# Another order of steps in the mixer phase: closes behind their value products, swap and peak further ahead

## The chip, the cores and the metric

The kernel runs on one NeuronCore of a Trainium2 chip. A core has a matrix engine (TensorE, PE in the profile), a vector engine (VectorE, DVE), a scalar engine (ScalarE, ACT), a general engine (GpSimd, POOL) and a queue engine that issues transfers (SyncE, SP). Each engine runs its own list of instructions in order; they meet through semaphores. Matrix products go to PSUM banks and are read from there by VectorE or ScalarE. The metric is the device time of one execution in microseconds; lower is better.

## The reference

One layer of a hybrid decoder: an RMS norm, one input projection, two mixers side by side, an output projection and a final norm, for a new sequence of 2048 tokens and for eight decoding sequences of four tokens.

```
qkv_raw, z_a, a_in, b_in, qkv_b, z_b = split(einsum('bld,de->ble', rmsnorm(x), w_in))
# mixer 1: gated delta rule, 4 heads of 128, in chunks
v_new = u_c - w_c @ S
o_c   = q_c @ S + a_c @ v_new
S     = S * gl + k_c^T @ v_new
# mixer 2: 8 heads of 64; windows (128, step 1), (512, step 4), (2048, step 16)
p = exp(s - rowmax(s));  num = p @ v;  den = sum(p)
o_b = merge over the three windows (num / den) * silu(z_b)
y = x + concat(rmsnorm(o_a) * silu(z_a), o_b) @ w_out
```

Both mixers run over the 2048 tokens of the prompt. The order of work within them is what the change touches; nothing that is computed changes.

## The kernel before

The kernel has four phases, one after the other, with a barrier between them: the projection (0 to about 800 us), the mixers, the decoding sequences, the output projection. The change touches the mixers' loop alone, from about 938 to 1480 us.

That loop runs over the 8 window heads h = 0 to 7. Beside window head h it walks through two chunks of 128 tokens of the delta rule (all four delta heads at once), c = 2h and 2h + 1, called chunk 0 and chunk 1 of the head (u in the code). While head h is normalized and multiplied with its values, the scores of head h + 1 are already computed. All engines follow one list of steps, made once by `head_order` (line 865), and each engine takes out of it what it has to do. There are three lists: `OPENING` for head 0, `BODY[0]` for heads 1 to 6 (heads 2 to 5 in a hardware loop over pairs of heads), `BODY[1]` for head 7, which has no next head.

The steps of the window mixer, for the 18 units k of a head:

- "exp g": ScalarE takes exponentials in place (L1577, sc_near or sc_class), with the row maxima `ntop` as bias. The first waits for the peak of its head.
- "turn k": TensorE transposes (L1461), ScalarE copies out (L1584).
- "mix m": TensorE multiplies with the values (L1483) into one of two banks `o_ps`. It comes two units behind its turn.
- "near b": ScalarE empties a bank of the near part (L1591).
- "close r", r = 0 to 3: VectorE adds a bank of the strided part to `ot` (L1749), GpSimd multiplies with the gate (L1301). Closes 0 and 1 come after mix 12, closes 2 and 3 after mix 17. Mix 13 waits for close 0, mix 15 for close 1.
- "score q": TensorE (L1424, L1425 or L1430, L1431) into one of two banks `s_ps`, VectorE masks, copies and takes maxima (L1693 or L1699), for the next head. Score q waits until score q - 2 is read.
- "spread" (VectorE L1710), "swap" (TensorE L1439), "peak" (VectorE L1719 to L1728): they bring together the maxima of the next head, one behind the other.

The delta rule's steps are in `DELTA_ORDER`. "cross" and "double" are the inverse by doubling (TensorE L1354, L1363, L1364; VectorE L1647, L1653, L1655). Then, for each chunk: "ks" (TensorE L1373, VectorE L1660, GpSimd L1269), "qs" (TensorE L1381, ScalarE L1555), "solve" (TensorE L1387, VectorE L1667, GpSimd L1273), "av" (TensorE L1398, VectorE L1672, then ScalarE's squares L1561), "su" (TensorE L1392, VectorE L1678, the new state), "grow" (GpSimd L1259), "norm" (GpSimd L1283 to L1292), "turn_o" (TensorE L1403, VectorE L1681, then a store). "rest" does nothing. The turn_o of chunk 1 stands in the next head as "carry".

The two lists are woven by numbers. `add(c, step)` appends a step of the window mixer with a cost c, and after each step as many delta steps are appended as the share of the cost spent so far calls for. So a cost does not move its own step, but every delta step around it.

Of the kernel before, what the change touches and what calls it, by code (L numbers as in the profile page):

```python
# [819 lines left out]
LAG = 2  # L820
CUTS = 3
UNITS = 18
# [42 lines left out]
def head_order(more, opening=False):  # L865

    order, cost = [("exp", 0)], [0 if opening else 18]

    def add(c, *step):
        order.append(step)
        cost.append(c)

    for k in range(UNITS + LAG):
        if opening and k == FIRST_DELTA:
            cost = [0] * len(cost)
        if opening and 0 < k <= SUBS:
            for row in range(2 * k - 1, min(2 * k + 1, BASE)):
                add(0, "sub", row)  # L880
        if opening and k == SUBS:
            add(0, "flip")
        if k < UNITS:
            add(4, "turn", k)
            if k in FIRST and k != FIRST[-1]:
                add(0, "exp", FIRST.index(k) + 1)
            if more:
                for q in range(UNITS):
                    if k == (LATEST[q] if q >= 8 else FIRST_NEAR + q // 2 if opening else LATEST[q] + q % 2):
                        add(5, "score", q)  # L890
        if more and k == UNITS:
            add(10, "spread")
        if k >= LAG:
            m = k - LAG
            add(8, "mix", m)
            if m < 8 and m % 2:
                add(0, "near", m // 2)
            if more and m == UNITS - LAG:
                add(10, "swap")
            if more and m == UNITS - 1:  # L900
                add(10, "peak")
            if m in (12, 17):
                for r in (0, 1) if m == 12 else (2, 3):
                    add(0, "close", r)

    delta = [("delta",) + s for s in DELTA_ORDER if (more or s[0] != "grow") and not (opening and s[0] == "carry")]
    woven, spent, given = [], 0, 0
    for step, c in zip(order, cost):
        woven.append(step)
        spent += c  # L910
        upto = len(delta) * spent // sum(cost)
        woven += delta[given:upto]
        given = upto
    return woven
# [89 lines left out]
def mixers(nc, env, D):  # L1004

    with ExitStack() as ctx:
# [49 lines left out]
        delta_stored = sem("delta_stored")  # L1056
        S_CREDIT, T_CREDIT, C_CREDIT = 2, UNITS, 4
        BODY = [head_order(True), head_order(False)]
        OPENING = head_order(True, True)
        PAIRS = SW_HEADS // 2  # L1060
        block = ctx.enter_context(nc.Block())
# [1634 lines left out]
```

How the kernel before makes its waits and increments, by code:

```python
def at_least(eng, sem, n):  # L83
    if n > 0:
        eng.wait_ge(sem, n)
# [99 lines left out]
        @block.sync  # L186
# [9 lines left out]
            def load_w(t):  # L196
                j, y = divmod(t, NK)
                sp.wait_ge(w_lo_done, NJ + t - 1 if t else 2)
                load_columns(P * j + COLS[y], w_raw[:, (t + 1) % 2], w_loaded[(t + 1) % 2])
# [1 line left out]
            def load_x(n):  # L201
                if n >= XS:
                    sp.wait_ge(xT_done, 2 * (n - XS) + 2)
                if n < NT:
                    sp.dma_start(x_slot[n % XS], D.x[P * n:P * n + P, :]).then_inc(x_loaded[n % XS], 16)
                else:
                    sp.dma_start(x_slot[n % XS][0:NS, :], D.x_sample).then_inc(x_loaded[n % XS], 16)
# [1 line left out]
            def store_rows(n):  # L209
                sp.wait_ge(t_out, n + 1)
                sp.dma_start(D.new_v[P * n:P * n + P, :], stage[:, n % 2, :]).then_inc(stage_stored[n % 2], 16)
            load_x(0)
            sp.dma_start(g_row[:], D.norm_g.unsqueeze(0).to_broadcast([P, D_MODEL])).then_inc(g_in_row, 16)
            load_wv(0)
            load_wv(1)
            load_x(1)
            load_wv(2)
            load_wv(3)
            load_columns(O_AB, ab_raw, ab_in)
            sp.wait_ge(ab_lo_done, 1)
            load_x(2)
            load_x(3)
            load_w(0)
# [11 lines left out]
            for n in range(NT - 4, NT):  # L236
                store_rows(n)
            sp.wait_ge(v_sam_out, 1)
            for b in range(DEC_BATCH):
# [117 lines left out]
        @block.tensor  # L357
        def _(pe):
            pe.wait_ge(ident_done, 1)
```

## Time and profile before

| | |
|---|---|
| median of 3 runs | 1913.91 us (1909.18 to 1929.31) |
| profiled execution | 1917.42 us, its span 1915.7 us |
| TensorE busy in the span | 1731.0 us (90%) |
| VectorE, ScalarE, GpSimd busy | 830.4, 640.2, 370.9 us (43%, 33%, 19%) |
| one head in the steady loop | about 66 us |
| mean granted clock of TensorE | 0.942 |

A timeline row reads: start in us, length in us, engine, line, operation, output and inputs with their shapes, how many instructions the row merges, and in brackets how long the engine stood idle before it and what released it. PE rows are matrix products, PEld the loads of their stationary operand, which come just ahead of them. A table by stage gives, for a stretch start:end, its length, the busy time and the number of instructions of PE, PEld, VectorE, ScalarE and GpSimd, the granted clock of TensorE as a share of 2.4 GHz, the share of the transfer engines and GB/s.

### The profile page before, as it was taken

To read this page: it belongs to the slowest core of one execution; us is meant where nothing else is said; L and a number is where in the kernel's file an instruction comes from. 1 tells how busy PE (TensorE), PEld (TensorE's weight loads), DVE (VectorE), ACT (ScalarE), POOL (GpSimd) and SP (SyncE) were. 2 spreads that over 40 slices of the span, in tenths; PEclk is the share of its full clock that TensorE was granted. 3 is DMA by queue.
4 is the path that set the end of the run, shared out by engine and by line. 5 is a ranking of instruction groups with operands and counts; after the bars stand their busy time and mean duration, and the time that the engine had idled before them with its cause. 6 is when DMAs were issued, how large, how long until landed. Compare 5 with 4: busy or idle time off the path is not lost. (4 is left out here: it accounts for less than half of the span.)

```text
span 1915.7 us, 27681 instructions
## 1 busy us (share of the span) xinstructions
PE 1731.0 (90%) x9686; PEld 1420.9 (74%) x9686; DVE 830.4 (43%) x1913; ACT 640.2 (33%) x1550; POOL 370.9 (19%) x372
## 2 busy tenths in 40 slices
PE   5999999999999999977799899899988578889896
PEld 5998878888888888865688778778876546667674
DVE  3435413522351153127854544444442565445552
ACT  4534312421231132111425445444534223333331
POOL 0000000000000010026132422342243333423321
PEclk9999999999999999989799999999989569899998
DMA  5424677776566877769857457645430486465650
GB/s 171 121 67 100 167 232 217 146 180 236 145 177 203 216 160 154 237 212 290 225 132 194 121 124 158 163 114 122 133 111 15 147 235 190 150 169 171 187 180 27
DMA packets 228267, 311.30 MB, mean 162 GB/s; under 512 B 62973, under 2 KB 176509, under 8 KB 218669
## 3 DMA queue, kind: packets, MB, share of 16 engines
q1 hardware_dynamic: 223540, 301.35, 58.6%
q10 hardware_dynamic: 4608, 8.39, 1.3%
q8 instruction: 72, 1.18, 0.3%
q14 instruction: 47, 0.38, 0.1%
HBM read 229.10 MB, written 147.56 MB: 197 GB/s over the span
## 5 line engine op out<-in xcount | busy, mean ns | idle before, releaser
L399 PE MATMUL pj<-hT_hi,w_hi 128*128 128x512 f32 x896 | 362.5, 405 | 1.8 <-DVE raw L652 1.8
L400 PE MATMUL pj<-hT_lo,w_hi 128*128 128x512 f32 x896 | 355.2, 396 | 0.0
L401 PE MATMUL pj<-hT_hi,w_lo 128*128 128x512 f32 x896 | 354.8, 396 | 0.0
L401 PEld LDWEIGHTS pj<-hT_hi,w_lo 128*128 128x128 f32 x896 | 168.8, 188 | 41.0
L399 PEld LDWEIGHTS pj<-hT_hi,w_hi 128*128 128x128 f32 x896 | 168.9, 188 | 39.8 <-issue 2.1
L400 PEld LDWEIGHTS pj<-hT_lo,w_hi 128*128 128x128 f32 x896 | 169.2, 189 | 37.0
L1483 PE MATMUL o_ps<-pt,vt 128*65 128x256 f32 (+3 forms) x560 | 150.3, 391 | 10.7 <-DVE ot L1749 6.6
L1584 ACT ACTIVATE pt<-pt_ps 128x512 f32<-128x512 f32 x144 | 84.9, 590 | 153.6 <-PE pt_ps L1461 153.5
L2360 PE MATMUL y_bank<-wo_hi,mh 128*128 128x512 f32 (+1 forms) x272 | 114.9, 422 | 6.8 <-POOL ml L2345 4.6
L2361 PE MATMUL y_bank<-wo_lo,mh 128*128 128x512 f32 (+1 forms) x272 | 112.5, 414 | 0.0
L2362 PE MATMUL y_bank<-wo_hi,ml 128*128 128x512 f32 (+1 forms) x272 | 112.3, 413 | 0.0
L614 DVE SCALAR_TENSOR_TENSOR acc<-raw,conv_wt,acc 128x512 f32<-128x512 f32 x144 | 108.3, 752 | 5.1
L1483 PEld LDWEIGHTS o_ps<-pt,vt 128*65 128x65 f32 x560 | 73.0, 142 | 37.6 <-issue 25.8
L603 DVE TENSOR_TENSOR w_lo<-w_raw,w_hi 128x1024 fp32r<-128x1024 f32 x28 | 34.3, 1225 | 121.2 <-ACT w_hi L477 121.0
L744 DVE TENSOR_TENSOR lo<-pj,hi 128x512 fp32r<-128x512 f32 x32 | 22.1, 691 | 141.0 <-ACT hi L572 134.9
L560 ACT ACTIVATE sil<-acc 128x512 f32<-128x512 f32 x48 | 30.4, 633 | 140.8 <-DVE acc L614 140.8
L563 ACT ACTIVATE xr<-pj 128x512 f32<-128x512 f32 x32 | 19.1, 598 | 168.4 <-PE pj L401 104.7
L750 DVE COPY xr<-tp 128x512 f32<-128x512 f32 x64 | 43.9, 686 | 71.1 <-PE tp L419 43.1
L1699 DVE CUSTOM_DVE_ANT_0 sc_class<-s_ps,near_and_class_tab 128x512 f32<-128x512 f32 (+3 forms) x128 | 57.9, 488 | 30.2 <-PE s_ps L1431 18.2
L1430 PE MATMUL s_ps<-kh,qs 128*128 128x512 f32 (+3 forms) x128 | 57.9, 452 | 13.9 <-DVE top L1699 10.8
L2360 PEld LDWEIGHTS y_bank<-wo_hi,mh 128*128 128x128 f32 (+1 forms) x272 | 53.0, 195 | 22.3 <-POOL ml L2345 4.7
L1364 PE MATMUL d_ps<-tri,cross 128*128 128x64 f32 x384 | 67.5, 279 | 0.0
(453 smaller groups left out, 3505.6 us busy)
## 6 DMA issues: line engine op xcount, KB each, us to landing
out_dram<-in_cache_k_win_dram SPq DMA_DIRECT2D x56, 584.0 KB, 8.4
out_dram<-in_cache_v_win_dram SPq DMA_DIRECT2D x56, 584.0 KB, 8.6
w_raw<-in_w_in_dram SPq DMA_DIRECT2D x31, 512.0 KB, 12.9
kq_all<-sil SPq DMA_DIRECT2D x32, 256.0 KB, 6.1
wqk<-hi SPq DMA_DIRECT2D x32, 256.0 KB, 5.8
wqk<-lo SPq DMA_DIRECT2D x32, 256.0 KB, 5.6
sc_class<-kq_all SPq DMA_DIRECT2D x16, 512.0 KB, 7.1
qs<-wqk SPq DMA_DIRECT2D x16, 512.0 KB, 7.4
```

Source lines behind the costliest of these rows:

```text
L399: pe.matmul(out, w_hi[s][:, k, :], hT_hi[:, k, cols], start=(k == 0), stop=False)
L400: pe.matmul(out, w_hi[s][:, k, :], hT_lo[:, k, cols], start=False, stop=False)
L401: mm = pe.matmul(out, w_lo[s][:, k, :], hT_hi[:, k, cols], start=False, stop=(k == KT - 1))
L614: dve.scalar_tensor_tensor(out=a, in0=x(r), scalar=w(r), in1=a, op0=ALU.mult, op1=ALU.add).then_inc(chain if r < CONV_W - 1 else conv_done, 1)
L1364: mm = pe.matmul(d_ps[u][:, 256 + 64 * n:256 + 64 * n + 64], x[:, n, :], blocks(tt[u], l, 1)[:, n], start=True, stop=True)
L1430: pe.matmul(out[:, at:at + w], in_tokens(qs[e][:])[:, r, b], by_step(kh[e][:])[:, r, 0:b + 1], start=True, stop=False)
L1483: mm = pe.matmul(o_ps[g % 2][0:HD + 1, P * first:P * first + w], vt[:, n, :], pt[:, k % CUTS, at:at + w], start=opened, stop=False, skip_g ...
L1584: act.activation(pt[:, k % CUTS, 0:w], pt_ps[k % 2][:, 0:w], ACT.Copy).then_inc(S["turned_out"], 1)
L1699: ins = dve.tensor_tensor_reduce(sc_class[:, r, class_at(b):class_at(b + 1)], s_ps[k % 2][:, at:at + w], E.class_tab[:, CHUNK - w:], SCALE ...
L2360: pe.matmul(y_ps[0:rows, :], mh[:, u, k, 0:rows], w_hi[:, k, cs], start=(k == 0), stop=False)
L2361: pe.matmul(y_ps[0:rows, :], mh[:, u, k, 0:rows], w_lo[:, k, cs], start=False, stop=False)
L2362: mm = pe.matmul(y_ps[0:rows, :], ml[:, u, k, 0:rows], w_hi[:, k, cs], start=False, stop=(k == KT - 1))
```

## The change

```diff
@@ -889,19 +889,19 @@ def head_order
         if more and k == UNITS:
-            add(10, "spread")
+            add(0, "spread")
         if k >= LAG:
             m = k - LAG
-            add(8, "mix", m)
+            folds = more and m == UNITS - LAG
+            add(0 if m == 12 or folds else 18 if m == 17 else 8, "mix", m)
             if m < 8 and m % 2:
                 add(0, "near", m // 2)
-            if more and m == UNITS - LAG:
-                add(10, "swap")
-            if more and m == UNITS - 1:
-                add(10, "peak")
+            if folds:
+                add(0, "swap")
+                add(26, "peak")
             if m in (12, 17):
                 for r in (0, 1) if m == 12 else (2, 3):
-                    add(0, "close", r)
+                    add(4 if m == 12 else 0, "close", r)
```

The peak moves from behind mix 17 to behind the swap, which stays behind mix 16. With other costs at mix 12, mix 16 and mix 17, the closes, the spread, the swap and the peak, the delta steps fall at other places of the list, in all three lists.

In heads 1 to 6, TensorE near mix 12 (L1483): L1373 is the key product of chunk 1.

```order
 L1461 MATMUL pt_ps<-ident,sc_class 128x128 x4
+L1373 MATMUL d_ps<-d_state,kq 128x128 x4
 L1483 MATMUL o_ps<-pt,vt 65x256 x2
-L1373 MATMUL d_ps<-d_state,kq 128x128 x4
 L1461 MATMUL pt_ps<-ident,sc_class 128x128 x4
```

The key product of chunk 1 now comes ahead of mix 12 instead of behind it.

In the same heads, TensorE at scores 13 to 15 (L1430 and L1431; score 15 is the one of 384 and 128 columns): L1403 transposes the output of chunk 0.

```order
 L1430 MATMUL s_ps<-kh,qs 128x512
 L1431 MATMUL s_ps<-kl,qs 128x512
+L1403 MATMUL d_ps<-ident,d_oo 128x128 x4
 L1430 MATMUL s_ps<-kh,qs 128x384
 L1431 MATMUL s_ps<-kl,qs 128x384
 L1430 MATMUL s_ps<-kh,qs 128x128
 L1431 MATMUL s_ps<-kl,qs 128x128
-L1403 MATMUL d_ps<-ident,d_oo 128x128 x4
```

The transposes now come ahead of score 15 instead of behind it.

At the end of the same heads, VectorE, before the change (L1710 spread, L1678 state, L1672 output of chunk 1, L1719 to L1728 peak, L1749 closes):

```order
L1710 TENSOR_TENSOR wide<-top,part 128x64 x2
L1678 TENSOR_TENSOR d_state<-d_ps,d_sg 128x512
L1672 TENSOR_TENSOR d_oo<-d_ps,four 128x512
L1719 TENSOR_TENSOR wide<-s_ps,part 128x64 x2
L1722 TENSOR_REDUCE topx<-wide 128x32
L1725 TENSOR_TENSOR ntop<-top,topx 128x16 x2
L1728 TENSOR_SCALAR ntop<-ntop 128x32
L1749 TENSOR_TENSOR ot<-o_ps,ot 65x4x128 x2
```

And of the change:

```order
L1678 TENSOR_TENSOR d_state<-d_ps,d_sg 128x512
L1710 TENSOR_TENSOR wide<-top,part 128x64 x2
L1719 TENSOR_TENSOR wide<-s_ps,part 128x64 x2
L1722 TENSOR_REDUCE topx<-wide 128x32
L1725 TENSOR_TENSOR ntop<-top,topx 128x16 x2
L1728 TENSOR_SCALAR ntop<-ntop 128x32
L1672 TENSOR_TENSOR d_oo<-d_ps,four 128x512
L1749 TENSOR_TENSOR ot<-o_ps,ot 65x4x128 x2
```

The state now comes ahead of the spread, and the peak ahead of the output of chunk 1. On TensorE the swap (L1439) moves ahead of the product L1398 that this output is read from.

In head 7, whose list has no scores, swap or peak, chunk 1's last steps move back: the product L1398 stands behind mix 17 instead of between mix 15 and mix 16, and on GpSimd close 0 stands ahead of the norm of chunk 0 instead of behind it. In heads 1 to 6 ScalarE's and GpSimd's order does not change.

## Rows read from the trace of the kernel before

**Rows 1.** Table by stage, one steady head; columns as told under the profile.

```profile
1086.00:1152.00 66.00, 60.30 (x428) 53.17 (x428) 30.88 (x108) 30.74 (x80) 21.36 (x25) 0.99 0.60 145
```

**Rows 2.** Waits of TensorE in the mixers: us in total, times, longest.

```profile
PE pt_ps L1461 <- ACT sc_near L1577: 11.3, 7, 3.0
...
PE o_ps L1483 <- DVE ot L1749: 6.6, 4, 1.7
```

**Rows 3.** Timeline of head 5 around the first close, columns as told above.

```profile
1329.71 0.68 PEld L1483 LDWEIGHTS o_ps<-pt,vt 128*65 128x65 f32 x4
...
1331.95 1.13 DVE L1660 SCALAR_TENSOR_TENSOR four<-d_ps,negc,vtok 128x128 f32<-128x128 f32 x4 [2.84 <-PE d_ps L1373]
...
1333.00 1.27 DVE L1749 TENSOR_TENSOR ot<-o_ps,ot 65x512 f32<-65x512 f32 x2
1333.75 3.02 POOL L1301 TENSOR_TENSOR zb<-ot,zb 64x512 f32<-64x512 f32 x2 [3.43 <-DVE ot L1749]
...
1333.82 1.04 PE L1483 MATMUL o_ps<-pt,vt 128*65 128x512 f32 x2 [1.65 <-DVE ot L1749]
```

**Rows 4.** The same timeline at scores 15 and 17.

```profile
1338.92 1.04 POOL L1292 TENSOR_TENSOR d_oo<-d_oo,ors 128x512 f32<-128x512 f32 x1
...
1339.12 0.54 PE L1430 MATMUL s_ps<-kh,qs 128*128 128x384 f32 x1 [0.56 <-DVE top L1699]
...
1340.05 0.42 PEld L1403 LDWEIGHTS d_ps<-ident,d_oo 128*128 128x128 f32 x4
...
1341.43 0.46 PE L1430 MATMUL s_ps<-kh,qs 128*128 128x256 f32 x1
```

**Rows 5.** The same timeline at the head's end.

```profile
1343.58 0.36 DVE L1710 TENSOR_TENSOR wide<-top,part 128x64 f32<-128x64 f32 x2
...
1345.41 0.69 DVE L1678 TENSOR_TENSOR d_state<-d_ps,d_sg 128x512 f32<-128x512 f32 x1 [1.48 <-PE d_ps L1392]
1345.93 1.06 PE L1398 MATMUL d_ps<-four,d_attn 128*128 128x128 f32 x8
...
1346.82 0.56 PE L1439 MATMUL s_ps<-wide,fold 128*128 128x64 f32 x4
...
1347.17 0.69 DVE L1672 TENSOR_TENSOR d_oo<-d_ps,four 128x512 f32<-128x512 f32 x1 [1.07 <-PE d_ps L1398]
...
1347.78 0.35 DVE L1719 TENSOR_TENSOR wide<-s_ps,part 128x64 f32<-128x64 f32 x2
1347.90 0.31 ACT L1561 ACTIVATE four<-d_oo 128x128 f32<-128x128 f32 x1 [3.14 <-DVE d_oo L1672]
...
1348.78 0.18 DVE L1728 TENSOR_SCALAR ntop<-ntop 128x32 f32<-128x32 f32 x1
...
1349.08 1.58 ACT L1577 ACTIVATE sc_near<-sc_near,ntop 128x128 f32<-128x128 f32 x4
...
1350.76 0.95 PE L1461 MATMUL pt_ps<-ident,sc_near 128*128 128x128 f32 x7 [1.68 <-issue]
...
1352.63 1.12 PE L1403 MATMUL d_ps<-ident,d_oo 128*128 128x128 f32 x4 [0.91 <-POOL d_oo L1292]
```

**Rows 6.** Timeline of the last head: mix 13, mixes 16 and 17, the last transposes.

```profile
1467.66 1.04 PE L1483 MATMUL o_ps<-pt,vt 128*65 128x512 f32 x2 [1.13 <-issue]
...
1474.25 1.89 PE L1483 MATMUL o_ps<-pt,vt 128*65 128x384 f32 x8
...
1479.89 1.12 PE L1403 MATMUL d_ps<-ident,d_oo 128*128 128x128 f32 x4 [3.74 <-POOL d_oo L1292]
```

**Rows 7.** Table by stage, at three ends of heads; the clock is third from last.

```profile
1216.00:1222.00 6.00, 3.55 (x31) 3.40 (x32) 2.05 (x7) 3.25 (x9) 5.75 (x6) 1.00 0.48 112
1282.50:1284.20 1.70, 0.00 (x0) 0.03 (x1) 1.50 (x3) 1.56 (x5) 1.18 (x3) 1.00 0.38 88
1284.20:1287.60 3.40, 3.30 (x15) 2.90 (x15) 0.42 (x1) 2.20 (x6) 3.16 (x5) 0.50 0.49 110
...
1420.80:1437.80 17.00, 16.83 (x73) 15.10 (x72) 2.58 (x7) 6.62 (x15) 4.73 (x5) 0.50 0.56 171
```

## Prediction, written before the changed kernel was timed

> **What bounds the kernel now.** I read the table of stages first: in one head of the steady loop (66 us) TensorE is busy for 60.3 us, VectorE 30.9, ScalarE 30.7, GpSimd 21.4, at full clock [rows 1]. So TensorE's order of work is the path, and an edit of order can win or lose only where TensorE stands still. The waits of TensorE within the mixer phase come next [rows 2]: they are small, and each recurs once a head. The timeline of one head then shows three places that the new order touches. I call them the close, the turned output and the head's end.
>
> *The close* [rows 3]. "mix 13" may start only when VectorE's first close has emptied its bank. VectorE does first the right-hand side of the second chunk (L1660, from 1331.95), then the two closes (L1749, 1333.00, 1.27 for both), and TensorE stands for 1.65 us until 1333.82.
>
> *The turned output* [rows 4]. GpSimd closes (3.02 us from 1333.75), then normalizes; its last operation, L1292, ends at 1338.92 + 1.04 = 1339.96. TensorE begins the transposes L1403 at 1340.05: no wait. What stood just ahead of them, score 15 (from 1339.12), had waited only 0.56 us for a score buffer.
>
> *The head's end* [rows 5]. VectorE adds the state until 1346.10, then the head's output (L1672) until 1347.86, then does the peak (L1719 to L1728, 1347.78 to 1348.96, that is 1.18 us). ScalarE's exponentials of the next head (L1577) start at 1349.08, and TensorE, with nothing else to do, waits 1.68 us for them, and 0.91 us more for GpSimd's L1292. In ScalarE's order the squares of L1672's output stand ahead of the exponentials, and they begin when L1672 ends. So before the change the peak runs on VectorE beside the squares on ScalarE: both are over at about 1349.0. The exponentials have two releasers, equally late, and only one of them is moved forward.
>
> **The change part by part.** No operation is added or removed; matrix work, transfers and bytes stay. In the six steady heads that prepare a next head (heads 1 to 6) the order of GpSimd and ScalarE stays too. What moves:
>
> 1. *Second chunk's key product (L1373) ahead of mix 12.* Its state is ready, and VectorE's L1660 follows it. It starts earlier by mix 12's four weight loads, 0.68 us [rows 3]; the closes follow, so mix 13 starts 0.7 us sooner. Mix 12 itself then ends near 1331.8, before the close wants it. Bounds: nothing (if a close came to wait for mix 12) to the whole 1.65. I take -0.7 a head.
>
> 2. *Transposes L1403 ahead of score 15.* The GpSimd chain runs from the first close: it is tied to the start of mix 13, and so is TensorE's work up to score 14; both shift by the same 0.7. TensorE now meets the transposes when it used to meet score 15, before 1339.12 in the old time, while the output is ready at 1339.96. It stands until 1340.05, transposes for 0.42, and begins score 15 at 1340.47 in place of 1339.12: +1.35. Nothing later gives this back: from score 15 to score 17 took 1341.43 - 1339.12 = 2.31 us, with the transposes between, because score 17 waits until VectorE has read score 15's bank. The transposes were free filling there, and now they are not. Bounds: the bare wait, 1340.05 - 1339.12 = 0.93 less 0.56 = 0.4 us, if score 17 came without its wait, to 1.4. I take +1.35, since the 2.31 us contain a wait for VectorE's read.
>
> 3. *Head's end.* New order on VectorE: state, spread, peak, head's output. On TensorE: mix 16, swap (L1439), output product L1398, mix 17. The spread now follows the state: 1346.10 + 0.36 (the old spread's time) = 1346.46; TensorE, free at 1345.9 for the next step, stands about 0.7 us. The swap goes 1346.6 to 1347.2, the peak about 1347.4 to 1348.6. L1672 queues behind it on VectorE, and L1398 is over by about 1348.2, so L1672 runs 1348.6 to 1349.3 in place of 1347.17 to 1347.86: +1.43. Behind it hang ScalarE's squares, then the exponentials, then TensorE's first transposes; and, through the squares, GpSimd's norm and the second wait of rows 5. All move by +1.43, though the maxima are known 0.4 us sooner. The stall of TensorE in front of the swap is contained in this, not added. If ScalarE's order hid it, the cost would be 0; if swap and peak came in full ahead of L1672, 1.18 + 0.56 = 1.7. I take +1.43.
>
> 4. *Products moved ahead of a mix or a score* (the doubling and crossing steps, L1398 of the first chunk ahead of score 11): TensorE has no wait there in the trace beyond 0.5 us at score 10, which stays. What covers them is a full queue of independent products; 0 taken, and up to 0.3 a head if it is gone.
>
> Six heads: 6 x (-0.7 + 1.35 + 1.43) = **+12.5 us**.
>
> 5. *The first head.* Swap and peak now stand in front of the second chunk's whole chain, so the peak's 1.18 us [rows 5] lie ahead of its VectorE steps; but at its end the peak is out of the way. Net between -1 and +1.2; I take +0.5.
>
> 6. *The last head* (no scores, its own order) [rows 6]. Closing directly behind mix 12 removes most of the 1.13 us wait. But there GpSimd's first close now stands ahead of its norm: close (1.5, half of the 3.02 of [rows 3]) and norm (3.2) begin only after mix 12, 5.3 us with VectorE's close ahead, while TensorE has about 3.7 us of work (a mix is 0.9, half of the 1.89) until the transposes L1403: a wait of 1.3 to 2. Then the head's last output product falls behind mix 16 and mix 17, whose products take 1.89 us, and the final chain (output, squares, norm, 3.74 us of TensorE's waiting) starts that much later. -1.1 + 1.6 + 1.9 = +2.4; bounds 0 and +4.
>
> 7. *Clock.* At some boundaries the granted clock falls to 1.2 GHz for one stretch of 3.3 us, with TensorE busy in nearly all of it [rows 7]; a fall can cost at most 1.6 us. I count four at the seven boundaries; rows 7 show one. More standing still at each could make it six or seven: 0 to +5, I take +0.8. The rows do not tie a fall to the length of one idle time: after 1.7 us without a matmul the clock is 0.50, while the boundary at 1216 to 1222, where TensorE issues nothing for about 3 us (the branch of the loop), stays at 1.00. The Trainium skill ("TensorE: Matmul & The Clock Gate", HAM oscillation) holds that only long idle gaps take the clock down; by it this term would be nothing and the sum 0.8 us less. The trace disagrees with it at 1284 us, so the term stays by the rows.
>
> Sum: 12.5 + 0.5 + 2.4 + 0.8 = +16.2 us. The profiled execution took 1917.42 us (span 1915.7), so 1933.6 on its scale. It lies 3.5 us above the median of the three timed runs, 1913.91; on that scale **1930 us**, 0.85% slower. What a measurement of this kernel can tell from no change is about 1%, that is below 1894.8 or above 1933.1.
>
> **The rivals.**
>
> *The maxima are what the exponentials wait for* (other side). If, contrary to the order on ScalarE, the next head's exponentials were released by the peak alone and L1672 did not come later, TensorE's 1.68 us at the head's end would go: 6 x (-0.7 + 1.35 - 1.68) = -6 us, with nothing from the last head 1908 us. For it: the peak ends at 1348.96 and the exponentials start at 1349.08. Against: the squares end at the same moment and are queued ahead. It decides if L1672 is late by less than 0.1 us. Chance 0.10.
>
> *The transposes' wait costs only itself.* If the 1.35 us is about 0.4, as in the lower bound, and the last head costs nothing: 6 x (-0.7 + 0.4 + 1.43) + 0.5 = +7.3, or 1921 us. For it: waits of neighbours often merge. Against: the 2.31 us between scores. Chance 0.22.
>
> *The clock becomes the bound.* With a fall at every boundary and a longer half-speed stretch at the last head (17 us of it stand there now [rows 7]): +8 on the sum, 1938 us. For it: TensorE's standing at a boundary grows from 2.6 to about 4 us. Against: the falls now come and go with no visible threshold. Chance 0.18.
>
> **How the numbers follow.** The forecast (1922 to 1936) has 0.50, the rivals 0.10, 0.22 and 0.18. The likeliest gives 1930; the range 1908 to 1938 reaches from the first rival to the third and leaves the rest out. Above 1933.1 lie a third of the forecast's half and most of the clock's case: 0.30. Below 1894.8 lies only the far end of the first rival: 0.02. Within 1%: 0.68.
>
> **What would show it.** Right: TensorE's wait ahead of mix 13 near 1.0 us; a new wait of about 1.4 us at L1403 in front of score 15, by GpSimd's L1292; in ScalarE's row the exponentials directly behind the squares, with the maxima done 0.7 us or more earlier; TensorE's wait at the first transposes of a head near 2.4 us; heads of 68 us in place of 66 to 67. Wrong: no new wait at L1403 (step 2), L1672 starting before the peak is over (step 3), or heads of the old length. If the mixer phase is unchanged and the time moved elsewhere, the whole argument is wrong.

## The result, and the profile after

| | before | after |
|---|---|---|
| median of 20 runs each, us | 1913.58 | 1927.82 |
| lowest to highest, us | 1905.45 to 1929.31 | 1921.01 to 1932.56 |
| span of the profiled execution, us | 1915.7 | 1928.6 |

The change makes the kernel 0.63% slower: ratio 1.0063, 95% interval 1.0046 to 1.0079 (the two medians of the table are 14.2 us or 0.74% apart, inside that interval). That is within 1%, as forecast, and the median is 2.2 us below the 1930 us of the forecast.

The timeline of head 5 after the change, around the first close (against [rows 3]):

```profile
1345.25 1.13 DVE L1660 SCALAR_TENSOR_TENSOR four<-d_ps,negc,vtok 128x128 f32<-128x128 f32 x4 [1.98 <-PE d_ps L1373]
1346.29 1.27 DVE L1749 TENSOR_TENSOR ot<-o_ps,ot 65x512 f32<-65x512 f32 x2
...
1347.11 1.04 PE L1483 MATMUL o_ps<-pt,vt 128*65 128x512 f32 x2 [0.79 <-DVE ot L1749]
```

TensorE's wait ahead of mix 13 is 0.79 us in place of 1.65. The same timeline at scores 15 and 17 (against [rows 4]):

```profile
1352.21 1.04 POOL L1292 TENSOR_TENSOR d_oo<-d_oo,ors 128x512 f32<-128x512 f32 x1
...
1353.30 0.66 PE L1403 MATMUL d_ps<-ident,d_oo 128*128 128x128 f32 x4 [1.46 <-POOL d_oo L1292]
...
1353.71 0.54 PE L1430 MATMUL s_ps<-kh,qs 128*128 128x384 f32 x1
...
1355.96 0.48 PE L1430 MATMUL s_ps<-kh,qs 128*128 128x256 f32 x1 [0.18 <-DVE top L1699]
```

Here is the new wait, 1.46 us, ahead of the transposes. Score 15 starts 0.41 us behind them. From mix 13 to score 15 takes 1353.71 - 1347.11 = 6.60 us, and took 1339.12 - 1333.82 = 5.30 us before [rows 3, 4].

At the head's end (against [rows 5]):

```profile
1359.96 0.69 DVE L1678 TENSOR_TENSOR d_state<-d_ps,d_sg 128x512 f32<-128x512 f32 x1 [1.87 <-PE d_ps L1392]
...
1360.57 0.35 DVE L1710 TENSOR_TENSOR wide<-top,part 128x64 f32<-128x64 f32 x2
...
1360.97 0.66 PE L1439 MATMUL s_ps<-wide,fold 128*128 128x64 f32 x4 [0.33 <-DVE wide L1710]
...
1361.47 1.11 PE L1398 MATMUL d_ps<-four,d_attn 128*128 128x128 f32 x8
...
1362.67 0.18 DVE L1728 TENSOR_SCALAR ntop<-ntop 128x32 f32<-128x32 f32 x1
1362.83 0.69 DVE L1672 TENSOR_TENSOR d_oo<-d_ps,four 128x512 f32<-128x512 f32 x1
...
1363.55 0.31 ACT L1561 ACTIVATE four<-d_oo 128x128 f32<-128x128 f32 x1 [4.24 <-DVE d_oo L1672]
...
1364.74 1.58 ACT L1577 ACTIVATE sc_near<-sc_near,ntop 128x128 f32<-128x128 f32 x4
...
1366.42 0.95 PE L1461 MATMUL pt_ps<-ident,sc_near 128*128 128x128 f32 x7 [2.14 <-issue]
```

The maxima are done at 1362.85, and the exponentials start at 1364.74: they stand 1.89 us behind finished maxima, in ScalarE's queue, behind the squares of an output that itself stood behind the peak. TensorE waits 2.14 us for them; it was 1.68. The waits of TensorE in the whole mixer phase, first the row of L1403 before the change, then the rows after it (the others before are in [rows 2]):

```profile
PE d_ps L1403 <- POOL d_oo L1292: 10.5, 7, 3.7
```

```profile
PE d_ps L1403 <- POOL d_oo L1292: 24.6, 15, 5.5
PE pt_ps L1461 <- ACT sc_near L1577: 11.2, 5, 3.0
...
PE o_ps L1483 <- DVE ot L1749: 3.2, 4, 0.8
```

The closes gave up half of their 6.6 us; the wait at L1403 comes 15 times in place of 7 and is the largest of all. The row of the first transposes has not grown in total (11.2 us, 11.3 before), but it holds 5 waits in place of 7; the single wait at an ordinary head's end has grown.

Last, the tables by stage. Each stretch of heads runs from the last instruction of one head's peak (L1728) to that of another, and the last one to the end of the mixers. Before: one head, five heads, and the last head with the tail of the mixers:

```profile
1081.43:1147.48 66.05, 60.52 (x433) 53.39 (x433) 31.05 (x108) 30.78 (x80) 21.57 (x24) 1.00 0.60 143
1081.43:1415.90 334.47, 306.70 (x2157) 271.35 (x2157) 155.60 (x540) 154.32 (x392) 107.89 (x120) 0.98 0.54 134
1415.90:1490.52 74.62, 56.12 (x357) 47.81 (x356) 18.88 (x40) 30.79 (x82) 23.20 (x28) 0.81 0.23 64
```

After, the same five heads, the last one, a head, two stretches of 3.4 us (one behind the wait at L1403 and one behind the head's end), and the start of the last head:

```profile
1083.27:1433.70 350.43, 319.42 (x2157) 281.20 (x2156) 156.31 (x540) 152.75 (x390) 107.75 (x120) 0.95 0.51 127
1433.70:1507.76 74.06, 52.63 (x366) 44.66 (x365) 19.56 (x41) 32.04 (x86) 23.15 (x28) 0.86 0.23 65
1293.84:1362.67 68.83, 62.45 (x433) 55.06 (x432) 31.30 (x108) 30.54 (x78) 21.54 (x24) 0.98 0.57 138
1285.80:1289.20 3.40, 3.27 (x14) 3.08 (x15) 1.80 (x12) 0.00 (x0) 0.71 (x1) 0.52 0.77 240
1299.50:1302.90 3.40, 3.40 (x18) 3.40 (x18) 1.40 (x5) 1.95 (x6) 3.40 (x3) 0.52 0.09 27
1438.60:1455.60 17.00, 16.17 (x121) 15.23 (x122) 3.67 (x9) 9.32 (x20) 6.47 (x6) 0.90 0.56 174
```

Five heads cost 15.96 us more, 3.2 each, at a granted clock of 0.95 in place of 0.98. The last head costs 0.56 us less. Its 17 us from 4.9 us behind the peak, which stood at 0.50 before and held 73 matrix instructions [rows 7], are at 0.90 now and hold 121.

### The profile page after: what moved, and what is told of

Read it like the earlier page. It is cut to its first block and busy times, and to the rows that moved or that the text cites. A ratio compares the mean times of both kernels' runs of the same rounds, so it can differ in the third digit from the quotient of the medians.

```text
span 1928.6 us, 27681 instructions
## 1 busy us (share of the span) xinstructions
PE 1733.6 (90%) x9686; PEld 1423.9 (74%) x9686; DVE 830.7 (43%) x1913; ACT 638.6 (33%) x1550; POOL 371.3 (19%) x372
## 5 line engine op out<-in xcount | busy, mean ns | idle before, releaser
L1483 PE MATMUL o_ps<-pt,vt 128*65 128x256 f32 (+3 forms) x560 | 150.3, 391 | 4.4 <-DVE ot L1749 3.2
L1483 PEld LDWEIGHTS o_ps<-pt,vt 128*65 128x65 f32 x560 | 73.2, 142 | 31.1 <-issue 19.4
L1430 PE MATMUL s_ps<-kh,qs 128*128 128x512 f32 (+3 forms) x128 | 58.1, 454 | 11.9 <-DVE top L1699 8.3
```

What stands on the lines that cost most here:

```text
L1430: pe.matmul(out[:, at:at + w], in_tokens(qs[e][:])[:, r, b], by_step(kh[e][:])[:, r, 0:b + 1], start=True, stop=False)
L1483: mm = pe.matmul(o_ps[g % 2][0:HD + 1, P * first:P * first + w], vt[:, n, :], pt[:, k % CUTS, at:at + w], start=opened, stop=False, skip_g ...
```

## The experiments

All kernels below are made from the kernel before unless it is said otherwise. `ahead(order, step, of)` is a helper of the experiments that takes a step out of a head's list and puts it directly ahead of another. Ratios are to the kernel before on the same chip, with 95% intervals. Timelines and tables by stage are of one execution of each kernel, while the times of one kernel's executions lie 11 to 29 us apart; so a stage's length is compared below together with its clock. The first four each make one part of the change.

**The key product alone** (close).

```diff
-        BODY = [head_order(True), head_order(False)]
+        BODY = [ahead(head_order(True), ("delta", "ks", 1), ("mix", 12)), head_order(False)]
```

> The kernel before with one step moved in heads 1 to 6: the key product L1373 of chunk 1 ahead of mix 12. Theory (sum of local waits): TensorE's wait ahead of mix 13 falls from 1.65 to about 0.8 us, the rest of the head is unchanged, so 6 x -0.85 = -5 us, 1908.5 us (ratio 0.9973). Rival (what is won there is lost at the next wait, since GpSimd's closes and norm set the pace): within 1 us of before, with a wait of about 0.8 us new at L1403 or at score 15.

Measured: 0.9959 (0.9932 to 0.9986). This part is a gain, of 0.41% or 8 us (by the interval 3 to 13, so the 5 us of the theory are within it). Its five heads and its last one, in the table by stage:

```profile
1079.73:1411.08 331.35, 309.75 (x2157) 273.95 (x2157) 155.32 (x541) 154.48 (x392) 107.88 (x120) 0.97 0.54 135
1411.08:1478.97 67.89, 49.28 (x357) 41.98 (x356) 18.87 (x40) 30.76 (x82) 23.20 (x28) 0.90 0.26 71
```

Five heads are 3.1 us shorter, 0.6 each. The rest of what this execution won is in the last head, which the edit does not touch: 67.89 in place of 74.62 us, at 0.90 in place of 0.81. No half-speed stretch of 17 us stands there. The waits of TensorE in it are those of the kernel before (3.37, 1.13 and 3.74 us at the first L1403, at mix 13 and at the last L1403): the 6.7 us are a matter of the clock, not of the order of work.

**The transposes alone** (turned output).

```diff
+        BODY = [ahead(head_order(True), ("delta", "turn_o", 0), ("score", 15)), head_order(False)]
```

> The kernel before with one step moved in heads 1 to 6: the transposes L1403 of chunk 0 ahead of score 15. Theory: a wait of 1.4 us at L1403 by GpSimd's L1292, of which 0.5 us stands in place of the wait at score 15, and 0.3 us of new waiting at score 17; a head is 1.35 us longer, 6 x 1.35 = +8 us, 1921.5 us (1.0042). Rival (the wait costs only itself): +0.4 us a head, +2.5 us (1.0013). Second rival (the clock): as the theory, but the granted clock falls to 0.50 behind the new wait in some heads, +12 us or more (1.006).

Measured: 1.0049 (1.0022 to 1.0076), 9.4 us. The table by stage, five heads and one stretch directly behind the new wait in one of them:

```profile
1084.98:1425.94 340.96, 309.01 (x2157) 271.72 (x2157) 156.13 (x541) 154.14 (x392) 107.67 (x120) 0.97 0.53 131
1348.90:1352.30 3.40, 3.27 (x15) 3.12 (x15) 2.44 (x14) 0.00 (x0) 0.99 (x1) 0.50 0.80 239
```

Five heads are 6.5 us longer, 1.3 each. From mix 13 to score 15, at full clock, its timeline has 1347.33 - 1340.74 = 6.59 us, against 5.30 before, so the wait by itself costs 1.29 of the forecast 1.35. So the rival that priced it at 0.4 falls. The stretches at 0.50 that the second rival expected came, 3.4 us behind this wait in each of the five heads, but the three behind the heads' ends went; the interval (4 to 15 us) leaves open which of 8 and 12 us is nearer.

**Swap and peak alone** (head's end).

```diff
+        BODY = [ahead(ahead(ahead(head_order(True), ("spread",), ("mix", 16)),
+                ("swap",), ("delta", "av", 1)), ("peak",), ("delta", "av", 1)), head_order(False)]
```

> The kernel before with the head's end of the change in heads 1 to 6: state ahead of spread, swap and peak ahead of L1398 and L1672. Theory: L1672 runs about 1.2 to 1.4 us later behind the peak, ScalarE's exponentials stay directly behind the squares and start as much later; a head is 1.2 to 1.4 us longer: +8 us, 1921.5 us (1.0042), TensorE's wait at the first transposes of a head from 1.65 to 2.2 us. Rival (the exponentials wait for the maxima): 1.3 us sooner instead, a ratio of 0.996. Second rival (the clock): more stretches at 0.50 behind each head's end, +11 us or more.

Measured: 1.0056 (1.0032 to 1.0080), 10.7 us. The table by stage:

```profile
1082.06:1428.32 346.26, 317.04 (x2157) 279.55 (x2156) 155.52 (x540) 154.53 (x390) 107.87 (x120) 0.96 0.51 130
```

Five heads are 11.8 us longer, 2.4 each, at 0.96 in place of 0.98. TensorE's wait at the first transposes is 2.15 to 2.19 us, as the theory had it. That the maxima come first is a loss, as the order on ScalarE had it; the price is that of the wait and of the clock together, as the second rival had it, since the wait alone was put at 1.2 to 1.4 a head.

**The last head alone** (its closes and mixes in the order of the change).

> The kernel before with the list of the change for head 7 alone. Theory: TensorE's wait ahead of mix 13 goes (-1.1 us), a wait of about 2 us at L1403 comes (GpSimd's close stands ahead of its norm), and the last product L1398 is the last of the phase (+1.9 us): +2.4 us, 1916 us (1.0013). Rival (clock): in the trace of the change the stretch of 17 us at 0.50 in head 7 lies behind its end and not at its start. If that comes from head 7's own list, this run shows it too, and head 7 is shorter than before by some us: a ratio of 0.998 or less. If it comes from where the head starts in time, the stretch stays where it was.

```diff
-            add(8, "mix", m)
+            add((0 if m == 12 else 18 if m == 17 else 8) if not more else 8, "mix", m)
+            add(4 if m == 12 and not more else 0, "close", r)
```

Measured: 1.0001 (0.9978 to 1.0024). The interval reaches from -4 to +4.6 us and so does not exclude the forecast +2.4. Its last head takes 74.94 us by the table by stage, and took 74.62, but half speed stands for 13.7 us at its start and stood for 17, so the two lengths do not compare the orders alone. The stretch stayed at the head's start: head 7's own list does not move it.

Two kernels of this series do compare them at nearly the same clock. The key product alone has the old list of head 7; the kernel below with the transposes put back has the new one; each has about 3 us of half speed there while TensorE works. From the start of the first transposes L1403 of head 7 to the start of the last, old list and new list:

```profile
1414.76:1468.81 54.05, 48.10 (x349) 41.31 (x350) 16.36 (x35) 28.88 (x74) 17.51 (x21) 0.97 0.20 60
```

```profile
1426.90:1483.31 56.41, 48.20 (x350) 41.49 (x350) 16.36 (x35) 29.25 (x74) 17.46 (x21) 0.95 0.18 57
```

The new list takes 2.36 us more with the same busy time. Its waits account for that: at mix 13 1.13 us go and at L1373 0.43, at L1403 of chunk 0 2.16 come, and at the last L1403 5.46 stand in place of 3.74: +2.3. So, by one execution of each, the order of the last head costs the 2.4 us of the forecast, and different amounts of half speed had hidden it.

The four parts add up to -0.41 + 0.49 + 0.56 + 0.01 = +0.65%, and the whole change measured +0.63%. Each part is known to about 0.25%, so the sum to no better than 0.5% or some 9 us: it agrees, but it does not show that the rest of the change costs nothing.

**Early peak with ScalarE's order turned too.** The lists of swap and peak alone, with the first exponentials of the next head ahead of the squares on ScalarE: a new step "next" ahead of the output of chunk 1, and in head 0's list too. (The line of `BODY` is cut short at "...", here and below.)

```diff
+        BODY = [... ("peak",), ("delta", "av", 1)), ("next", 0), ("delta", "av", 1)), head_order(False)[1:]]
-                h = 2 * i + e
-                if step == "exp":
+                h = 2 * i + e + (step == "next")
+                if step in ("exp", "next"):
```

> The head's end of the change in heads 1 to 6 (as e3_peak), and ScalarE's first exponentials of the next head ahead of the squares in its list. Theory (the early peak of the change gains nothing because ScalarE's list has the squares ahead of the exponentials): now the exponentials start at the end of the peak, about 0.5 us sooner than in the kernel before and 1.8 sooner than in e3_peak; TensorE's wait at the first transposes falls from 2.1 to about 0.5 us, but the squares are done 1.6 us later than in e3_peak, and the wait at the second chunk's transposes L1403 grows to 3 to 4 us. Sum per head 0 to +1.5 against e3_peak: 1.005 to 1.010 of before. Rival (the order on ScalarE does not matter): as e3_peak, 1.0056.

Measured: 1.0066 (1.0041 to 1.0091), within the theory's range and no better than 1.0056 with ScalarE's old order. Its timeline at the head's end:

```profile
1363.35 0.18 DVE L1728 TENSOR_SCALAR ntop<-ntop 128x32 f32<-128x32 f32 x1
...
1363.57 1.60 ACT L1577 ACTIVATE sc_near<-sc_near,ntop 128x128 f32<-128x128 f32 x4 [3.58 <-DVE ntop L1728]
...
1365.26 0.95 PE L1461 MATMUL pt_ps<-ident,sc_near 128*128 128x128 f32 x7 [0.31 <-issue]
...
1369.78 1.12 PE L1403 MATMUL d_ps<-ident,d_oo 128*128 128x128 f32 x4 [3.56 <-POOL d_oo L1292]
```

This shows that ScalarE's order was what kept the exponentials: now they start 0.04 us behind the maxima, and TensorE's wait for them falls to 0.31 us. But the squares now stand behind four exponentials, so GpSimd's norm is late, and the wait turns up at L1403, 3.56 us. At this place the head's end has two results to deliver, and whichever of them is queued first makes the other late.

**Early peak, with the second wait covered.** Swap, peak and first exponentials move far ahead, before the product of the new state of chunk 1 ("su", 1), so that they no longer stand just ahead of the head's output on VectorE. In the next head the carry (whose transposes L1403 wait for GpSimd) moves behind turn 2, and score 1 moves ahead of turn 2, so that it fills the wait.

```diff
+        BODY = [... ("swap",), ("delta", "su", 1)), ("peak",), ("delta", "su", 1)), ("next", 0), ("delta", "su", 1)), ("score", 1), ("turn", 2)), ("delta", "carry", 1), ("exp", 2)), ("delta", "cross0", 0), ("delta", "double0", 1)), head_order(False)[1:]]
```

> The kernel before, with swap and peak ahead of the product of the state (su, L1392), ScalarE's first exponentials of the next head right behind the peak and ahead of the squares, and in the next head score 1 ahead of turn 2 and the transposes L1403 of chunk 1 behind turn 2. Theory: the peak runs while VectorE waits for L1392, the exponentials while ScalarE waits for L1672; TensorE's 1.65 us at the first transposes go, and the wait at L1403 is covered by scores 0 and 1: 1.5 to 2.5 us less a head, 9 to 15 us in all, a ratio of 0.992 to 0.995. Rival (GpSimd's norm sets the pace at the head's start): the wait reappears at L1403 or cross 0, ratio 0.998 to 1.002.

Measured: 0.9968 (0.9943 to 0.9994), a gain of 6 us where the theory had 9 to 15, and between the theory's range and the rival's. The timeline of the next kernel, which has the same end of a head, shows what is left.

**The same with the key product ahead of mix 12.**

> e6_early_peak and, with it, the one move of the change that won: the key product L1373 of chunk 1 ahead of mix 12 (as e1_key_product). Theory: the two gains lie at different places of a head and add: 0.0041 below e6, a ratio of about 0.989. Rival: e1's gain was partly the clock, and the sum is smaller, 0.0015 to 0.003 below e6.

Measured: 0.9907 (0.9872 to 0.9942), median 1896.43 beside 1913.93 us: the fastest so far, 17.5 us below the kernel before. It is 0.61% below the kernel just told of, where the theory had 0.41%; with six runs and these intervals that does not decide how the two gains add. Its timeline at the head's end:

```profile
1339.92 0.18 DVE L1728 TENSOR_SCALAR ntop<-ntop 128x32 f32<-128x32 f32 x1
1340.14 1.60 ACT L1577 ACTIVATE sc_near<-sc_near,ntop 128x128 f32<-128x128 f32 x4 [1.23 <-DVE ntop L1728]
1341.77 0.69 DVE L1672 TENSOR_TENSOR d_oo<-d_ps,four 128x512 f32<-128x512 f32 x1 [0.83 <-PE d_ps L1398]
...
1343.12 0.94 PE L1461 MATMUL pt_ps<-ident,sc_near 128*128 128x128 f32 x7
...
1346.05 0.63 PE L1461 MATMUL pt_ps<-ident,sc_near 128*128 128x128 f32 x4 [1.05 <-issue]
...
1347.22 0.66 PE L1403 MATMUL d_ps<-ident,d_oo 128*128 128x128 f32 x4 [0.54 <-POOL d_oo L1292]
```

The exponentials start 0.04 us behind the maxima and 1.6 us ahead of the head's output, the first transposes have no wait; 1.05 us are left at turn 2 and 0.54 at L1403. The table by stage, five heads and one of them:

```profile
1079.29:1404.09 324.80, 304.80 (x2156) 267.63 (x2155) 155.79 (x540) 154.39 (x390) 107.81 (x120) 0.99 0.55 137
1275.53:1339.92 64.39, 60.67 (x432) 53.27 (x431) 31.16 (x108) 30.88 (x78) 21.55 (x24) 1.00 0.60 147
```

A head is 1.7 us shorter than before at the same full clock. The idea of the change, maxima early, pays when what stands on the same queues behind them moves as well.

**The change with its two waits filled.** To price the clock by itself: the changed kernel with 9 products of 64 columns ahead of a head's first transposes and 6 ahead of the transposes L1403 of chunk 0. They write to banks that are free then, and nothing reads them. In the trace each of them is two matrix instructions, so a head has 30 more. Its line numbers are 3 to 5 higher.

```diff
+                    for n in range(0 if u else 6):
+                        pe.matmul(d_ps[0][:, 64 * (n % 8):64 * (n % 8) + 64], ident[:], ident[:, 0:64], start=True, stop=True)
...
+                    for n in range(9 if k == 0 else 0):
+                        pe.matmul(pt_ps[0][:, 64 * (n % 8):64 * (n % 8) + 64], ident[:], ident[:, 0:64], start=True, stop=True)
```

> The changed kernel, and in the two waits that it lengthens TensorE multiplies something that nobody reads (9 products of 64 columns ahead of the first transposes of a head, 6 ahead of chunk 0's L1403), about as long as the waits; outputs are the same. Theory (the step of the prediction on the clock was too small: part of the change's loss is stretches at 0.50 behind these waits): the stretches behind head ends and behind L1403 go, heads fall from 68.8 to 71 us to about 68, and the kernel takes 5 to 12 us less than the change, a ratio of 0.998 to 1.004 to before. Rival (the longer heads of the change are waits alone): heads stay at 69 to 71 us, ratio 1.006 or more.

Measured: 1.0055 (1.0027 to 1.0083), against 1.0063 of the change. Five heads, the last head, and one head:

```profile
1086.20:1429.33 343.13, 325.62 (x2307) 288.13 (x2306) 156.04 (x540) 152.79 (x390) 107.73 (x120) 0.99 0.52 130
1429.33:1507.80 78.47, 58.08 (x395) 50.39 (x394) 19.57 (x41) 32.04 (x86) 23.14 (x28) 0.83 0.23 62
1293.98:1361.75 67.77, 64.54 (x463) 57.02 (x462) 31.20 (x108) 30.55 (x78) 21.55 (x24) 1.00 0.57 140
```

In the heads the filling did what it was meant for: the clock rises from 0.95 to 0.99, and the five heads lose 7.3 of their 16 us; a head at full clock is 67.77 us, 1.7 more than before the change. The filling hardly lengthens a head by itself: from mix 13 to score 15 it takes 6.60 us as in the change, and from score 17 to the next first transposes 10.53 against 10.46. But the last head is 4.4 us longer than the change's (78.47 against 74.06), with a half-speed stretch of 13.7 us at its start, and the time as a whole hardly moves. So the heads behaved as the theory said, nearly half of their loss was the clock, and in this execution the last head lost most of what they won. The time as a whole lies between the theory's range (up to 1.004) and the rival's (from 1.006).

**The change with the transposes put back behind score 15.**

```diff
+        BODY = [ahead(head_order(True), ("delta", "turn_o", 0), ("score", 16)), head_order(False)]
```

> The changed kernel with one step put back in heads 1 to 6: the transposes L1403 of chunk 0 again behind score 15. Theory: the wait of 1.46 us at L1403 goes, the 0.5 us at score 15 come back, and with them the stretches at 0.50 that start behind L1403: what e2_transposes cost alone (0.5%) comes back whole, a ratio of 1.0010 to 1.0020. Rival (the parts of the change do not add, since the closes come earlier in it): 1.0035 or more, with part of the wait left at L1403.

Measured: 1.0026 (0.9996 to 1.0057). That gives back 0.37% of the change's 0.63%, near the +0.49% of the transposes alone; the interval takes in both theories and decides nothing between them. Its timeline does: there is no wait at L1403, 0.58 us at score 15, and 1343.39 - 1338.08 = 5.31 us from mix 13 to score 15, as before the change. The wait went whole, so the rival that left part of it is refuted.

**The last head and its carry in the better order too.** The fastest kernel so far, with the carry and the crossing product of chunk 0 behind turn 2 in head 7 as well.

> e7_early_peak_close, and in head 7 the transposes L1403 of chunk 1 of head 6 and cross 0 of chunk 0 behind turn 2 in place of ahead of turn 0. Theory: TensorE's wait of 3.4 to 3.9 us at the start of head 7 shrinks to about 1.5 us (turns 0 to 2 stand in it), 2 us less, and if the long stretch at 0.50 there goes too, 4 to 7 us less: a ratio of 0.986 to 0.990. Rival (the long stretch comes from the thin list of head 7, not from the wait): 1 to 2 us less, the stretch stays.

Measured: 0.9898 (0.9869 to 0.9928), median 1895.18 us. That is not clearly better than 0.9907. In its trace the stretch at 0.50 at the start of head 7 is there still, and takes 20.5 us, where the fastest kernel so far had 10.2: TensorE's wait there fell from 3.75 us to 1.99, but the stretch did not go with it, as the rival had it.

**A mix ahead of the second transposes.** The kernel just told of, with mix 0 ahead of the transposes that still waited about 1.05 us.

```diff
+        BODY = [... ("mix", 0), ("turn", 2)), ...]
```

> e9_last_head_too, and mix 0 ahead of turn 2 in heads 1 to 6, to stand in the wait of 1.0 to 1.1 us there. Theory: that wait falls to about 0.3 us, the wait at L1403 behind it stays or grows a little: 0.3 to 0.8 us a head, 2 to 5 us, 0.001 to 0.0025 below e9. Rival (GpSimd's norm sets the pace): the 0.7 us reappear at L1403, no difference.

Measured: 0.9980 (0.9949 to 1.0011), a loss against 0.9898. The head's start without this move (the kernel just told of):

```profile
1339.93 0.94 PE L1461 MATMUL pt_ps<-ident,sc_near 128*128 128x128 f32 x7
...
1345.73 1.08 PE L1354 MATMUL d_ps<-tri,d_nt 128*128 128x64 f32 x8 [0.18 <-issue]
```

And with it:

```profile
1276.19 0.94 PE L1461 MATMUL pt_ps<-ident,sc_near 128*128 128x128 f32 x7
...
1280.29 0.66 PE L1403 MATMUL d_ps<-ident,d_oo 128*128 128x128 f32 x4 [0.42 <-POOL d_oo L1292]
...
1281.99 1.94 PE L1354 MATMUL d_ps<-tri,d_nt 128*128 128x64 f32 x8 [1.05 <-DVE za L1681]
```

Mix 0 had covered VectorE's step behind L1403 (L1681). Moved ahead, it uncovered it: the wait of 1.05 us stands there now. One filling product covers one wait only. But the order at the head's start did not lose: from the first transposes to L1354 it takes 5.80 us in both kernels, and no other step has moved. The five heads, without and with the move:

```profile
1074.39:1400.93 326.54, 306.49 (x2156) 269.30 (x2155) 155.84 (x540) 154.22 (x390) 107.70 (x120) 0.99 0.55 137
```

```profile
1072.54:1408.07 335.53, 314.75 (x2156) 276.59 (x2155) 155.84 (x541) 154.76 (x390) 107.65 (x120) 0.96 0.53 133
```

The same instructions take 9.0 us longer, at a clock of 0.96 in place of 0.99. So a wait that only changed its place went with more time at half speed.

## Why the prediction held, and where its steps missed

The total came out 2.2 us above the measurement. The order of work was mostly sized well; the clock's term was far too small in the heads and had the wrong sign in the last head. That these two errors nearly cancel is luck, and so is part of the rest: of the 12.9 us between the two profiled executions the phases that the change does not touch hold -1.4 (+2.9 ahead of the mixers, -4.3 behind them).

- *The key product, -0.7 a head.* Held: the wait ahead of mix 13 went from 1.65 to 0.79 us, a gain of 0.86, and alone it gave 0.6 a head in five heads, at a slightly lower clock (0.97 in place of 0.98).
- *The transposes, +1.35 a head.* Held: mix 13 to score 15 grew by 1.30 us, and by 1.29 in the kernel with this move alone. The reading that decided it was that the 2.31 us between scores 15 and 17 contained a wait that had been free room for the transposes: after the change it is 1355.96 - 1353.71 = 2.25 us without the transposes in it.
- *The head's end, +1.43 a head.* The mechanism held; the size was somewhat too large. From score 17 to the first transposes of the next head it took 1350.76 - 1341.43 = 9.33 us before and 1366.42 - 1355.96 = 10.46 after, that is +1.13. The working set state, spread, swap and peak one behind the other and had L1672 start 2.5 us behind the state's end (1346.10 to 1348.6). Measured, the state ended at 1360.65 and L1672 started at 1362.83, 2.18 us behind: the steps follow each other more closely than was allowed (the spread starts by the records 0.08 us ahead of the state's end, the swap 0.05 behind the spread's, the peak 0.04 behind the swap's), and the swap waited 0.33 us and not about 0.7.
- *The other moved products, 0.* Within the bounds of 0 and 0.3: from the first transposes to mix 13, in a head without a fall, it took 1132.54 - 1083.47 = 49.07 us before and 1346.18 - 1297.77 = 48.41 in the filled kernel, 0.66 less, where the wait alone gives 0.86. That leaves about 0.2 a head.
- *The first head, +0.5.* From its first transposes to those of the next head it took 77.6 us before and 77.3 after; -0.3 is within the bounds of -1 and +1.2.
- *The last head, +2.4.* The order held: at nearly the same clock the new list takes 2.36 us more. But the stage went from 74.62 to 74.06 us, because less half speed stands in it. From the first L1403 of head 7 to the last it took 1479.89 - 1419.58 = 60.31 us before and 1497.14 - 1439.14 = 58.00 after, 2.3 less; with the order at +2.4 the clock gave back about 4.7. The waits came as told. The timeline of the last head after (against [rows 6]):

```profile
1483.67 1.11 PE L1403 MATMUL d_ps<-ident,d_oo 128*128 128x128 f32 x4 [2.19 <-POOL d_oo L1292]
...
1497.14 1.12 PE L1403 MATMUL d_ps<-ident,d_oo 128*128 128x128 f32 x4 [5.47 <-POOL d_oo L1292]
```

- *The clock, +0.8.* This is the step that failed. A head at full clock takes 66.05 us before, and 67.77 with the change's order (the filled kernel). Five heads took 334.47 - 5 x 66.05 = 4.2 us more than that before, and 350.43 - 5 x 67.77 = 11.6 after. So of the 16.0 us that the five heads lost, 5 x 1.72 = 8.6 is the order of work, where 5 x 2.08 was forecast, and 7.4 is left for the clock. (Not all of the 4.2 and the 11.6 is the clock: the head with the branch of the loop takes 67.44 us before the change at a clock of 1.00, 1.4 more than another. The 7.4 is the clock's if the branch costs the same in both.) Half speed stood for 10.2 us in the five heads before, three times 3.4 behind a head's end. After, it stood for 37.4 us: 27.2 behind heads' ends, now behind all five and three times for 6.8, and 10.2 in three heads behind the new wait at L1403. I had counted boundaries only, had taken every fall at one length, and had expected hardly any more of them; the place in the middle of a head I had not seen. On the other side the half speed in the last head went from 17 us [rows 7] to two stretches of 3.4, worth the 4.7 us above. In all the clock took about 2.7 us in these stages, the difference of two terms that were each several times the 0.8 forecast.

On the page that was weighed: the Trainium skill ("TensorE: Matmul & The Clock Gate", HAM oscillation) puts the fall of the clock down to long idle gaps. Here a wait like that of 1.46 us at L1403, in a stream of dense small products, is followed in three of five heads by a stretch at 0.52. By that rule filling such waits should change nothing in the clock, and the filled kernel's heads had 0.99 against 0.95: here rule and measurement differ.

Of the rivals, the one in which the maxima release the exponentials is refuted by the timeline: the exponentials start 1.89 us behind the maxima. The kernel that turned ScalarE's order let the maxima release them and won nothing, since the head's output still came late; where neither was late (the fastest kernels) there was a gain. The rival in which the transposes' wait costs 0.4 us is refuted by its own kernel. The third, the clock as the bound, described the heads well and the last head wrongly: a fall at every boundary came, a longer half-speed stretch at the last head did not.

## What to carry to other kernels

Before an operation is moved forward because another engine waits for its result, list every releaser of that engine's next step and its queue: where two releasers end together (here about 0.1 us apart), moving one gains nothing, and what it displaces in the shared queue is the price. A step that costs nothing where it stands may be covering a wait; the time between its neighbours tells, not its own wait. And when an order does shorten one wait, look at the next in the same queue before taking the gain as given: here the early peak alone lost 0.56%, with its followers moved and covered as well it won 0.32%, and with the close in addition 0.93%. Last, compare a stage before and after at the same granted clock, or between two instructions at full clock: by its length alone the last head seemed to cost nothing, and its order costs 2.4 us.

## What the runs showed of the hardware

In the filled kernel four of five heads take 67.6 to 67.8 us at a clock of 1.00 (the fifth, with the loop's branch and 6.8 us of half speed, 72.4), while the heads of the change take 68.8 to 71.1 at 0.93 to 0.98. The granted clock fell to 1.2 GHz behind waits of 1.5 us and of 2.1 us among dense small products, and 15 products of 64 columns a head, written into these waits, raised the mean over five heads from 0.95 to 0.99. A wait of 1.05 us that only changed its place, with 5.80 us for the steps around it in both kernels, went with 0.96 in place of 0.99 and 9.0 us in five heads.

The half speed at the start of the last head was 17 us in the profiled execution before the change, 3.4 after, 3.4 with the key product alone, 13.7 with the waits filled or with the last head's list alone, and 10.2 and 20.5 in the two fastest kernels. It is worth up to 6.7 us (74.62 against 67.89), more than the last head's edit. What decides its length stays open.
